# The experts' sum of a mixture-of-experts block kept in PSUM, its scatter in two fp32r parts, and a reordered routing seam

**Profiler page.** How to read it: one execution, slowest core, us unless ns; L and a number is a source line. 1 busy time by engine, 2 the same in 40 slices (tenths; PEclk the granted TensorE clock), 3 DMA queues, 4 the chain that set the end, 5 groups by cost and what they waited for, 6 DMA issues and landing times.

```text
span 1720.5 us, 20850 instructions
## 1 busy us (share of the span) xinstructions
PE 1642.6 (95%) x7944; PEld 1351.0 (79%) x7945; DVE 1310.1 (76%) x1234; ACT 945.0 (55%) x924; POOL 93.1 (5%) x102
## 2 busy tenths in 40 slices
PE   3999999999989999997999999999999999999996
PEld 3877887788878878876887888888788888878884
DVE  7998586888668655767888989888898988855545
ACT  2344554433343445544777767677776767734342
POOL 1006020000000040100000000000000000000000
PEclk9999999999999999996999999999999999999998
DMA  8996434988338634355998989899898989945500
GB/s 329 364 345 217 143 116 188 362 311 319 119 120 336 240 135 141 130 210 211 347 369 314 372 311 368 330 349 373 309 374 310 361 338 348 374 173 183 184 25 26
DMA packets 64744, 450.38 MB, mean 262 GB/s; under 512 B 9106, under 2 KB 9106, under 8 KB 10516
## 3 DMA queue, kind: packets, MB, share of 16 engines
q1 hardware_dynamic: 63956, 449.27, 69.0%
q0 software_dynamic: 704, 0.05, 0.0%
HBM read 448.24 MB, written 1.05 MB: 261 GB/s over the span
## 4 chain that ended last, share of the span: by engine, by line
PE 91%; DVE 6%; ACT 1%; issue 1%; DMA 1%; SPq 0%; POOL 0%; DVEq 0%; ACTq 0%; POOLq 0%
PE ps L827 25%; PE ps L829 25%; PE ps L828 25%; PE ps L1244 2%; PE ps L1251 2%; PE ps L938 2%; DVE w_lo L1326 1%; PE ps L1071 1%; PE ps L1073 1%; PE ps L1074 1%; PE ps L1106 1%; PE ps L870 1%; DMA X<-in_x_dram 1%; PE ps L1097 1%; DVE nat L1341 1%
## 5 line engine op out<-in xcount | busy, mean ns | idle before, releaser
L1326 DVE TENSOR_TENSOR w_lo<-raw_a,w_hi 128x2048 fp32r<-128x2048 f32 x190 | 436.5, 2303 | 157.1 <-ACT w_hi L553 153.9
L1326 DVE TENSOR_TENSOR w_lo<-raw_b,w_hi 128x2048 fp32r<-128x2048 f32 x185 | 423.3, 2291 | 84.0 <-ACT w_hi L553 81.7
L553 ACT ACTIVATE w_hi<-raw_a 128x2048 fp32r<-128x2048 f32 x190 | 362.2, 1911 | 137.0 <-DMA raw_a<-in_stream_dram 69.4
L553 ACT ACTIVATE w_hi<-raw_b 128x2048 fp32r<-128x2048 f32 x185 | 353.9, 1913 | 61.6 <-PE ps L829 61.6
L827 PE MATMUL ps<-w_hi,xt_hi 128*128 128x512 f32 (+1 forms) x864 | 342.6, 397 | 6.1 <-DVE xt_lo L1364 6.1
L829 PE MATMUL ps<-w_hi,xt_lo 128*128 128x512 f32 (+1 forms) x864 | 335.1, 388 | 0.0
L828 PE MATMUL ps<-w_lo,xt_hi 128*128 128x512 f32 (+1 forms) x864 | 334.6, 387 | 0.0
L827 PE MATMUL ps<-w_hi,xg_hi 128*128 128x512 f32 x632 | 258.6, 409 | 1.5 <-DVE xg_lo L1733 1.5
L829 PE MATMUL ps<-w_hi,xg_lo 128*128 128x512 f32 x632 | 247.4, 392 | 0.0
L828 PE MATMUL ps<-w_lo,xg_hi 128*128 128x512 f32 x632 | 246.2, 390 | 0.0
L827 PEld LDWEIGHTS ps<-w_hi,xt_hi 128*128 128x128 f32 x864 | 163.5, 189 | 40.4 <-DVE xt_lo L1364 7.4
(11 more groups left out here) (233 smaller groups left out, 1722.0 us busy)
## 6 DMA issues: line engine op xcount, KB each, us to landing
raw_b<-in_experts_dram SPq DMA_DIRECT2D x168, 1024.0 KB, 4.8
raw_a<-in_stream_dram SPq DMA_DIRECT2D x128, 1024.0 KB, 5.5
raw_a<-in_experts_dram SPq DMA_DIRECT2D x98, 1024.0 KB, 4.8
raw_b<-in_stream_dram SPq DMA_DIRECT2D x29, 1024.0 KB, 5.1
table<-in_mix_table_dram SPq DMA_DIRECT2D x2, 576.0 KB, 5.5
X<-in_x_dram SPq DMA_DIRECT2D x1, 1024.0 KB, 10.6
G<-in_post_mix_dram SPq DMA_DIRECT2D x2, 512.0 KB, 5.8
G<-in_post_ffn_dram SPq DMA_DIRECT2D x2, 512.0 KB, 6.8
```

Of the source, the lines that this page charges most:

```text
L553: act.activation(w_hi[:, at % SPLIT_SLOTS, :], raw(j), ACT.Copy).then_inc(hi_done, 1)
L1326: dve.tensor_tensor(w_lo[:, a, :], raw(j), w_hi[:, a, :].bitcast(F32), ALU.subtract).then_inc(lo_done, 1)
```

**Old kernel.**

| what | value |
|---|---|
| time, median of 3 runs (lowest to highest) | 1727.65 us (1726.49 to 1731.02) |
| profiled execution: its own time / its span | 1722.26 us / 1720.5 us |
| TensorE / VectorE / ScalarE busy | 95% / 76% / 55% of the span |
| DMA busy (mean of 16 engines) | 69% |
| granted TensorE clock, mean of the span | 0.98 |
| share of TensorE in the chain that ended last | 91% |
| last product of the mixer starts / ends | 769.04 / 769.43 us |
| `pick` of the first expert written | 794.05 us |
| first product of the first expert starts | 802.35 us |
| last product of the last expert starts / ends | 1699.39 / 1699.78 us |
| first sum of squares of the last norm starts | 1706.71 us |
| its first scaling by `rstd` starts | 1711.77 us |

**Task.**

```python
def swiglu(h, w_gate, w_up, w_down):
    return (jax.nn.silu(h @ w_gate) * (h @ w_up)) @ w_down

def moe_swiglu(h, w_router, b_router, w_exp_gate, w_exp_up, w_exp_down):
    logits = (h @ w_router).astype(jnp.float32) + b_router.astype(jnp.float32)
    top_vals, top_idx = lax.top_k(logits, TOP_K)
    top_w = jax.nn.softmax(top_vals, axis=-1)
    combine = jnp.sum(jax.nn.one_hot(top_idx, N_EXPERTS, dtype=jnp.float32) * top_w[..., None], axis=-2)
    out = jnp.zeros_like(h)
    for e in range(N_EXPERTS):
        y = swiglu(h, w_exp_gate[e], w_exp_up[e], w_exp_down[e])
        out = out + combine[..., e:e + 1].astype(h.dtype) * y
    return out
# per layer: x = x + g1 * rms_norm(mixer(h)); h = rms_norm(x) * (1 + sc2) + sh2
#            y = swiglu(h) or moe_swiglu(h);  x = x + g2 * rms_norm(y)
```

**Modification.** The sum of the experts lives in PSUM banks 4 to 7 for the whole mixture. A one-tile expert's rows are split in a high and a low part (`y_hi`, `y_lo`, fp32r) and scattered with accumulation into these banks; the dense expert weighs its inner activations and lets its down products accumulate into the same banks. The gather is split in two halves around the last slab, and the last expert does none. Experts 0 and 7 are taken out of TensorE's loop. One-tile experts use banks 0 to 3. In the seam VectorE does the norm of tile 1 ahead of the low parts of tile 0, TensorE runs 26 extra fp32 128-column matmuls into an unused place (`fill`), and the small routing operations are merged. Clearing moves to GpSimd.

```diff
@@ GpSimd
+            pool.wait_ge(mod_done, 24)
+            pool.wait_ge(x_done, 2 * TILES * LAYERS - TILES)
+            pool.memset(pickT[:, :].bitcast(F32), 0.0).then_inc(y_zero, 1)
+            pool.wait_ge(home_psum, 4)
+            pool.wait_ge(tr_done, 2 * TR_LAYER)
+            pool.memset(y_hi[:, :].bitcast(F32), 0.0).then_inc(y_zero, 1)
+            pool.memset(y_lo[:, :].bitcast(F32), 0.0).then_inc(y_zero, 1)
...
@@ ScalarE, seam and experts
-                high_parts(0)
+                if not keep:
+                    high_parts(0)
                 root(1)
...
+                table_in(ACT.Exp, 3)
+                home(0)
+                home(1)
...
+                high_parts(0)
                 high_parts(1)
...
+                    if tiles == 1:
+                        act.wait_ge(pe_done, m0 + PASS)
+                        act.wait_ge(sw_ready, e + 1)
+                        act.activation(y_hi[:, :], pair(1), ACT.Copy, scale=slot_w[:, 0:1]).then_inc(y_hi_ready, 1)
+                    if e < EXPERTS - 1:
+                        gathered_high(1, e * 2 + 4, free)
...
             for t in range(TILES):
-                act.wait_ge(y_added, 4 * (EXPERTS + 1) + 2 * (t + 1))
-                square(t, y_sum[:, t, :], h_tmp[:, :, :, :].rearrange("p a b n -> p (a b n)") if t == 0 else
+                act.wait_ge(back_psum, TILES * EXPERTS + t + 1)
+                square(t, pair(2 + t), h_tmp[:, :, :, :].rearrange("p a b n -> p (a b n)") if t == 0 else
...
@@ TensorE
+            def fill(n):
+
+                for _ in range(n):
+                    pe.matmul(ps(5)[:, P:2 * P], ident, ident, start=True, stop=True)
...
-                                ins = product([ps(4 + 2 * t + half) for t in range(tiles)], xs, M_STATIC + k,
-                                              i * 1024 + half * 512, 512, g == 0 and i == 0, g == GF - 1 and i == 1)
+                                if tiles == 1:
+                                    ins = product([ps(2 + half)], xs, M_STATIC + k, i * 1024 + half * 512, 512,
+                                                  g == 0 and i == 0, g == GF - 1 and i == 1)
+                                else:
+                                    ins = product([ps(4 + 2 * t + half) for t in range(tiles)], xs, M_STATIC + k,
+                                                  i * 1024 + half * 512, 512, False, g == GF - 1 and i == 1, True)
...
+                    fill(26)
+                    pe.wait_ge(xn_ready, 2 * TILES * LAYERS)
+                    turn_tile(tr + TR_H2, 1, h_nat[:, 1, :], 4 * (2 * l + 1))
                     logits_of(0)
                     home(0)
-                    pe.wait_ge(xn_ready, 2 * TILES * LAYERS)
-                    turn_tile(tr + TR_H2, 1, h_nat[:, 1, :], 4 * (2 * l + 1))
                     logits_of(1)
                     home(1)
...
-            def back(i):
-
-                t, half = divmod(i, 2)
-                pe.matmul(ps(6 + i % 2), pickT[:, t * P:(t + 1) * P], y_one[:, half * 512:(half + 1) * 512],
-                          start=True, stop=True).then_inc(back_psum, 1)
+            def gather(i, at):
+
+                for kk in range(4):
+                    k = 4 * i + kk
+                    for t in range(TILES):
+                        ins = pe.matmul(ps(at)[:, kk * P:(kk + 1) * P], h_nat[:, t, k * P:(k + 1) * P],
+                                        pick[:, t, :], start=(t == 0), stop=(t == 1))
+                ins.then_inc(xg_psum, 1)
+
+            def scatter(first=False):
+
+                for t in range(TILES):
+                    to = pickT[:, t * P:(t + 1) * P]
+                    for half in range(2):
+                        o = ps(4 + 2 * t + half)
+                        c = slice(half * 512, (half + 1) * 512)
+                        pe.matmul(o, to, y_hi[:, c], start=first, stop=False, skip_group_check=True)
+                        ins = pe.matmul(o, to, y_lo[:, c], start=False, stop=True, skip_group_check=True)
+                    ins.then_inc(back_psum, 1)
...
                     if k == 1:
-                        pe.wait_ge(y_ready, e * 3 + 3)
-                        back(0)
-                        back(1)
-                    if k == 2:
-                        pe.wait_ge(y_added, e * 4 + 6)
-                        back(2)
-                        back(3)
...
+                        pe.wait_ge(y_ready, of(1, 1))
+                        scatter(first)
+                    if last:
+                        return
                     if k == PASS - 2:
-                        pe.wait_ge(pick_ready, e * 2 + 4)
-                        gather()
+                        pe.wait_ge(pick_ready, of(2, 4))
+                        gather(0, free)
+                    if k == PASS - 1:
+                        pe.wait_ge(xg_ready, of(2, 3))
+                        gather(1, free)
...
@@ VectorE, seam
+                if keep:
+                    modulated_tile(mod, step0, l_of, 0, (0,))
+                    variance(1)
+                    added(1)
+                    modulated_tile(mod, step0, l_of, 0, (1,))
+                    next_normed(1)
+                    modulated_tile(mod, step0, l_of, 1)
+                    return
...
@@ VectorE, routing
-            for t in range(TILES):
-                for j in range(2):
-                    link(dve.tensor_scalar(one_hot[:, t, j, :], iota[:, 0:EXPERTS], best_f[:, t, j:j + 1], None, ALU.is_equal))
+            link(dve.tensor_tensor(one_hot[:, :, :, :], number, per_pick(best_f[:, :, :]), ALU.is_equal))
...
             pick_expert(0, 0)
-            dve.wait_ge(home_psum, 4)
-            dve.memset(y_sum[:, :, :], 0.0).then_inc(y_added, 4)
-            dve.wait_ge(y_added, 4)
-            dve.memset(y_one, 0.0).then_inc(y_ready, 1)
-            dve.memset(pickT[:, :], 0.0).then_inc(y_ready, 2)
-            gathered_low(0)
+            for t in range(TILES):
+                low_tile(2 * TR_LAYER - 4, None, t)
+            gathered_low(0, 1, 1)
+            gathered_low(1, 2, 3)
+            expert_split(1, M_STATIC)
...
@@ VectorE, experts
+                    if weigh:
+                        for t in range(tiles):
+                            ins = dve.scalar_tensor_tensor(act_m[:, t, :], act_s[:, t, :], all_w[:, t:t + 1], v[:, t, :],
+                                                           ALU.mult, ALU.mult)
...
-                        if k in (1, 2):
-                            add_back(2 * k - 2)
-                            add_back(2 * k - 1)
...
+                    if tiles == 1:
+                        dve.wait_ge(y_hi_ready, e + 1)
+                        dve.wait_ge(sw_ready, e + 1)
+                        dve.scalar_tensor_tensor(y_lo[:, :], pair(1), slot_w[:, 0:1], y_hi[:, :].bitcast(F32),
+                                                 ALU.mult, ALU.subtract).then_inc(y_ready, 1)
+                    if e < EXPERTS - 1:
+                        gathered_low(1, e * 2 + 4, free)
...
-            for i in range(4):
-                t, half = divmod(i, 2)
-                dve.wait_ge(back_psum, EXPERTS * 4 + i + 1)
-                y = y_sum[:, t, half * 512:(half + 1) * 512]
-                dve.tensor_tensor(y, y, ps(6 + i % 2), ALU.add).then_inc(y_added, 1)
             for t in range(TILES):
                 variance(t)
                 inverse(t)
-                add_norm(LAYERS - 1, 1, t, y_sum[:, t, :], h_nat[:, t, :])
+                add_norm(LAYERS - 1, 1, t, pair(2 + t), h_nat[:, t, :])
```

More of the change, by code:

```diff
@@ L315, in hybrid_block_kernel @@
         h_nat = sb("h_nat", [P, TILES, D])
-        y_sum = sb("y_sum", [P, TILES, D])
+        in_turn = ExitStack()
+        y_sum = sb("y_sum", [P, TILES, D], where=in_turn)
+        in_turn.close()
+        y_hi = sb("y_hi", [P, D], F32R)
+        y_lo = sb("y_lo", [P, D], F32R)
         att_hi, att_lo = (att_parts[:, i, :, :] for i in range(2))
@@ L771, in _, with gathered_high @@
                     seam(l, 0, ATT_M[l] + 8, tr + TR_H2, lambda i: expert_split(i, M_STATIC, 0), True)
[L773 to L781, removed]
+            def gathered_high(i, value, at):
+                act.wait_ge(xg_psum, value)
+                dst = xg_hi[:, 4 * i:4 * i + 4, :].rearrange("p k n -> p (k n)")
+                act.activation(dst, ps(at), ACT.Copy).then_inc(xg_hi_ready, 1)
             act.wait_ge(routed, 1)
-            gathered_high(0)
+            gathered_high(0, 1, 1)
+            gathered_high(1, 2, 3)
             for e in range(EXPERTS):
@@ L792, in expert @@
                 def expert(tiles):
-                    turned = 3 if tiles == TILES else 6
+                    free = 1 if tiles == 1 else 3
                     for k in range(PASS):
                         expert_split(k + 2, m0, uses)
[L796 to L801, removed]
+                        ffn_task(k, tiles, m0, group0, picked=e)
+                        if k == 4 and tiles == TILES:
```

(107 more changed lines are left out.)

150 lines of the change are left out of this document (65 added, 85 removed).

**Predicted.** The prediction took TensorE to bound the experts, busy without a gap at full clock. Scatter 15, last gather 3.7, end 8.5 and seam 9 sum to 36 us, so 1691.5 us, range 1684 to 1702.

**After the run.** Faster: a run takes 1.0% less time than it did.

The changed kernel took 1708.36 us (median of 4 runs, 1701.96 to 1711.13) against 1727.07 us (4 runs, 1722.14 to 1731.02). The ratio is 0.9898 with a 95% interval of 0.9875 to 0.9921: 1.0% faster, where 2.1% was forecast, and outside the forecast range. The profiled execution of the changed kernel took 1707.65 us with a span of 1705.9 us.

The account below looks back on a forecast made before the run.

Parts of the forecast that it names:

- The scatter saves 1.9 us for each of 8 experts, 15 us: Each expert's scatter: fp32 matmuls taking 3.8 us become eight fp32r products taking 1.8; 15 us saved over 8 experts.
- The boundary work seems to fit under the slabs: Expert boundaries: VectorE loses four additions, gains one low-part pass; the work hides under the slabs, with no cost counted.
- the 5 us of idle time a boundary that was feared: Expert boundaries: `y_lo` and half the gather queue behind a slab's split, TensorE idles eight times, about 1731 us; no separate chance.
- The last gather goes, 3.7 us: Last expert: its gather, 3.7 us on TensorE, is dropped and comes off the time.
- The end: 12.4 us become 3.8: Last product to first scaling: adding, clearing, scattering and squaring shrink to one scatter, one sum of squares, root chain; 8.5 us go.
- The seam gives 9 us, and the clock may still fall: Routing seam: reordering 4 us, merged routing 1.5, logits 1.5, earlier first product 1, gather 6.7 to 3.7; 9 counted.

Follow-up runs that it names:

- the other order: Changed kernel with TensorE's seam order as before, logits and home copy of tile 0 ahead of tile 1's transposes: 1707.72 us, ratio 0.9892 to the kernel before.

**Why the prediction was right and wrong.**

The direction was right. The size was not: 1691.5 us was forecast, 36 us less than before, and 1708.4 was measured, 19 us less by the medians and 16.6 us less by the traces, counted from the mixer's last product.

The main cause of the gain is the scatter in two fp32r parts. With the whole change kept, but the scatter done by one fp32 matmul a bank, the kernel took 1722.8 us, 0.9973 of before, and 13.3 us more in its trace than with the two parts: that is 13.3 of the 16.6 us. Three steps of the forecast failed by about as much each: the seam gave 3.8 us instead of 9; the work at the boundaries between experts, put at nothing, cost 4.8; and the way in which TensorE's loop was cut, which had no term, cost 4.6. A run shows the last: with the first expert put back into the loop the kernel took 1699.9 us, 0.9838 of before instead of 0.9898, and the distance of the first two scatters fell from 104.0 to 99.4 us. That trace is shorter by 8.3 us in all, since 2.6 us went from the last scatter and 1.0 from the seam as well.

The forecast, term by term:

- "The scatter saves 1.9 us for each of 8 experts, 15 us." The mechanism holds: TensorE set the pace of the experts, and what left it came off the time. The saving of one scatter was 1.57 us, not 1.9: the 1.88 us of a group of four records is their busy time, and it includes the tail of the last matmul, under which the next product already runs. From start to start the four take 1.71 us, so a whole fp32 scatter 3.43, and the eight fp32r products, one every 0.23 us, take 1.86.
- "The boundary work seems to fit under the slabs." This is a step that failed, though the 5 us of idle time a boundary that was feared did not come: TensorE waits 0.31 us there. A pass got shorter by 1.10 us only (100.49 to 99.39). With the gather split, half of it stands ahead of the last slab where the whole stood before, and the last slab's left operand `aT_lo` is ready 0.31 us too late. With the fp32 scatter a pass was 0.47 us longer than before, which is what the new boundary costs. Into the dense expert, which doesn't read the gathered tokens at all but waits for both halves of them, it was 1.52 us more.
- The forecast had no term for the way the loop was cut. The first expert as straight-line code ahead of the loop costs 4.6 us at the loop's entry (104.0 against 99.4 us between the scatters), of which 4.1 stand in the rows as two waits. What ended these waits is in no row by name; that they come with the cut is shown by the run with the first expert in the loop, where they are gone. The Trainium skill, in "Runtime: NRT & Kernel Launch", section "Instruction fetch mechanics", says that instructions are prefetched in sequence and that a taken branch to code outside the engine's window stalls it until the page has been fetched. The trace agrees as far as it goes: two packets of instructions of 16 KB each moved between 898 and 908 us of the changed kernel, and none of that size in any later pass of the loop. In all six traces with the changed code every wait at the loop's entry, every one ahead of the first expert's first product and every one in the last scatter ends 1.2 to 1.8 us behind the landing of such a packet. But with the first expert in the loop one moved at the same place (899.89 us) without a wait, so packets alone don't prove a stall.
- "The last gather goes, 3.7 us." The gather did go, but it had covered the turn of the last group: 1.50 us of waiting for `aT_lo` came out from under it, so 2.2 us were won. A wait of 1.16 us for `pickT` early in the dense expert went as well, which was not counted; with one scatter's 1.57 us that is 4.9, about the 4.8 measured in the dense expert.
- "The end: 12.4 us become 3.8." From the last product to the first scaling it was 5.7 us, so 6.7 were won and not 8.5. The missing part is a wait of 2.42 us without a releaser behind the first matmul of the last scatter. With expert 0 back in the loop it was gone and this stretch took 3.1 us, better than forecast. Taken on its own, on the kernel before, leaving the last scatter and its additions out brought the time to 1717.1 us, 0.9938 of before.
- "The seam gives 9 us, and the clock may still fall." This step failed too: 3.8 us. The norm of tile 1 did come 4.5 us sooner behind the mixer's end (4 were forecast), but its logits ended only 2.3 us sooner and the first `pick` was written 3.5 sooner. The clock fell to 0.5 some 10 us behind the mixer's end, while TensorE did the 8-column logits, and logits, copy and gather then took their old lengths (the gather 6.60 us against 6.66). Without the 26 extra matmuls the clock fell 4 us sooner and the seam was 2.1 us longer, but 1.5 of that was a longer wait without a releaser ahead of the first product, and the time was 0.9895 of before, no other than with them (0.9898). With ten more of them and tile 0's logits done first, the clock held through the logits, the gather took 3.86 us and the seam was 3.5 us shorter (25.95 against 29.49 us), though 1.6 us of it were given back in the first slabs. The time was 0.9867 of before, with an interval that overlaps the changed kernel's. So the clock in the seam is worth some us in the traces; that the 26 matmuls, where they stood, gained any time is not shown. A second loss stands behind the gather: in the four kernels with another seam or with the first expert back in the loop, the first product started 1.0 to 2.1 us after the last pass over the gathered tokens had ended (0.2 us before it in the changed kernel), so it waited for something else there.

Sum of what the traces show: the scatter in eight experts 12.6 us, the dense expert's two waits and gather 3.4, the end 6.7, the seam 3.8; less 4.6 at the loop's entry, 0.47 in each of seven boundaries (3.3) and 1.5 into the dense expert. That is 17.1, against 16.6 measured.

What stays open: what exactly ended the waits without a releaser, and why the one in the last scatter is there in three of the six traces with the changed end (2.08 to 2.42 us) and not at all in the others. A 16 KB packet of instructions started within 0.3 us of that scatter's start in all six, so its presence alone doesn't decide. The wait went with edits that leave its own code alone; its place among the instructions may decide, and no run tested it by itself.

**What to carry to other kernels.**

Where an engine sets the pace without a gap, the rows price a removal well, but from start to start and not by the busy time of a group, and only if what the removed work covered is priced too: here a gather that went away uncovered 1.5 us of another wait. Taking the first or last turn out of an engine's loop is not free for that engine: look behind the cut for waits whose releaser had long been done, or that have none, and compare with the same place in the next turn. Extra matmuls meant to keep the clock up left the first long group behind them as slow as before (6.60 us) where they all stood ahead of the small matmuls; with ten more among and behind these it took 3.86. They are to be judged by that group, by the wait behind it and by the whole time, in which neither run showed a gain of theirs that is clear of noise.

**What the runs showed of the hardware that was not expected.**

A row of eight equal matmuls had a wait of 2.42 us behind its first (1691.69 to 1694.51 us), though their operands had last been written by 1539 us; in the run with expert 0 back in the loop, with the same source lines, it had none.

In the changed kernel packets of 16 KB of instructions move on queue q8 in straight-line code and in the first pass of a loop (six between 899 and 990 us), and none moves in its later passes (1004 to 1505 us).

The moment at which the clock falls differs by 3 us between kernels with nearly the same work: 10 us behind the mixer's end in the changed kernel and with the fp32 scatter, 13 us with expert 0 in the loop and with the other order. The seam took 29.5 and 29.8 us in the first two and 28.5 and 27.9 in the other two. The Trainium skill, in "TensorE: Matmul & The Clock Gate", section "What's actually happening", says that the number of matmuls that run at the low clock after a start differs from run to run of one kernel; no run here shows that, as each kernel has one profile; what these traces show is a spread between kernels, and in the moment of the fall.

TensorE can show a busy share of 5.00 us in 5.00 and still lose its clock: from 780 to 785 us of the changed kernel it was busy throughout, with 8-column products in long part, and the granted clock went from 1.0 to 0.5 (0.65 in the mean). It had waited 0.89 us shortly before, from 778.6 to 779.5 us.
